# An unused tile of 64 bytes between the split weights and the tile x

### What does this kernel compute?

```python
def swiglu(x, w13, w2):
    a, g = jnp.split(x @ w13, 2, axis=-1)
    return (jax.nn.silu(a) * g) @ w2
...
    for e in range(N_EXPERTS):
        y = y + gate[..., e:e + 1] * swiglu(x, w13[e], w2[e])
```

### What does the change do?

One tile of 64 bytes for each partition is declared behind `w_lo` and used by nothing. `raw`, `w_hi` and `w_lo` keep their addresses; `x` and all tiles declared behind it begin 64 bytes later.

```diff
         raw = sb("raw", [P, RAW, UW])
         w_hi = sb("w_hi", [P, SPL, UW], F32R)
         w_lo = sb("w_lo", [P, SPL, UW], F32R)
+        sb("w_gap", [P, 16])
         x = sb("x", [P, TT, D])
         xT_hi = sb("xT_hi", [P, KC, S], F32R)
         xT_lo = sb("xT_lo", [P, KC, S], F32R)
```

### What does the profiler show before the change?

The page is one execution under the profiler, slowest core; times in us unless marked ns, Lnnn a source line. Parts: engine busy times, 40 slices in busy tenths (PEclk is TensorE's granted clock), DMA queues, the critical chain, the costliest instruction groups (busy, mean ns, idle before and its releaser), DMA issues.

```text
span 2230.8 us, 35000 instructions
## 1 busy us (share of the span) xinstructions
PE 2193.2 (98%) x13541; PEld 1940.1 (87%) x13541; DVE 1730.3 (78%) x1734; ACT 1333.5 (60%) x1226; POOL 267.0 (12%) x207
## 2 busy tenths in 40 slices
PE   8999999999999999999999999999999999999998
PEld 8899999989988888888888888787898999888997
DVE  5557544655788888888888888889788877798776
ACT  5644444464477777777777777676546444645444
POOL 2000000100000000000000000115293000590000
PEclk9999999999999999999999999999999999999999
DMA  9445655744599999999999999999733545434551
GB/s 294 149 134 172 207 187 188 239 128 149 189 329 365 373 379 372 377 366 380 370 379 367 379 367 379 354 371 378 237 115 131 190 170 199 143 124 163 177 198 46
DMA packets 309655, 569.57 MB, mean 255 GB/s; under 512 B 10322, under 2 KB 146244, under 8 KB 309488
## 3 DMA queue, kind: packets, MB, share of 16 engines
q1 hardware_dynamic: 303792, 548.53, 70.1%
q0 software_dynamic: 5776, 19.85, 2.8%
HBM read 562.56 MB, written 10.50 MB: 257 GB/s over the span
## 4 chain that ended last, share of the span: by engine, by line
PE 84%; POOL 5%; DVE 4%; ACT 2%; POOLq 2%; issue 1%; DVEq 1%; DMA 0%; ACTq 0%
PE ps L705 26%; PE ps L707 26%; PE ps L706 26%; POOL agT L687 3%; POOLq L686 2%; DVE w_lo L1883 2%; POOL tap L681 2%; PE ps L1147 1%; ACT w_hi L1450 1%; PE ps L921 0%; PE ps L756 0%; PE ps L913 0%; PE ps L1130 0%; PE ps L767 0%; DVE stat L2017 0%
## 5 line engine op out<-in xcount | busy, mean ns | idle before, releaser
L1883 DVE TENSOR_TENSOR w_lo<-raw,w_hi 128x2048 fp32r<-128x2048 f32 x518 | 1196.5, 2317 | 296.7 <-ACT w_hi L1450 292.9
L1450 ACT ACTIVATE w_hi<-raw 128x2048 fp32r<-128x2048 f32 x518 | 986.2, 1909 | 321.2 <-PE ps L707 313.0
L705 PE MATMUL ps<-xT_hi,w_hi 128*128 128x256 f32 (+1 forms) x1712 | 488.8, 286 | 6.3 <-DVE xT_lo L1914 3.5
L706 PE MATMUL ps<-xT_lo,w_hi 128*128 128x256 f32 (+1 forms) x1712 | 484.1, 283 | 0.0
L707 PE MATMUL ps<-xT_hi,w_lo 128*128 128x256 f32 (+1 forms) x1712 | 484.1, 283 | 0.0
L705 PE MATMUL ps<-w_hi,xg_hi 128*128 128x512 f32 x896 | 359.8, 402 | 3.6 <-DVE w_lo L1883 3.6
L707 PE MATMUL ps<-w_hi,xg_lo 128*128 128x512 f32 x896 | 353.6, 395 | 0.0
L706 PE MATMUL ps<-w_lo,xg_hi 128*128 128x512 f32 x896 | 353.4, 394 | 0.0
L705 PEld LDWEIGHTS ps<-xT_hi,w_hi 128*128 128x128 f32 (+1 forms) x1712 | 325.4, 190 | 11.9 <-issue 5.9
L706 PEld LDWEIGHTS ps<-xT_lo,w_hi 128*128 128x128 f32 (+1 forms) x1712 | 325.6, 190 | 1.5
L707 PEld LDWEIGHTS ps<-xT_hi,w_lo 128*128 128x128 f32 (+1 forms) x1712 | 325.5, 190 | 0.3
(11 more groups left out here) (488 smaller groups left out, 2633.0 us busy)
## 6 DMA issues: line engine op xcount, KB each, us to landing
raw<-in_exp_w SPq DMA_DIRECT2D x336, 1024.0 KB, 6.3
raw<-in_ffn_w_up SPq DMA_DIRECT2D x44, 1024.0 KB, 5.1
raw<-in_w_in SPq DMA_DIRECT2D x41, 1024.0 KB, 6.1
raw<-in_ffn_w SPq DMA_DIRECT2D x33, 1024.0 KB, 5.1
raw<-in_ffn_w_down SPq DMA_DIRECT2D x22, 1024.0 KB, 5.4
raw<-in_w_gate SPq DMA_DIRECT2D x16, 1024.0 KB, 8.6
raw<-in_w_out SPq DMA_DIRECT2D x8, 1024.0 KB, 4.8
raw<-in_w_o SPq DMA_DIRECT2D x6, 1024.0 KB, 5.5
```

The costliest lines, as they stand in the source:

```text
L705: pe.matmul(out, lhs[0], rhs[0], start=first, stop=False)
L706: pe.matmul(out, lhs[0], rhs[1], start=False, stop=False)
L1450: act.activation(w_hi[:, u.const % SPL, 0:width], raw[:, u.const % RAW, 0:width], ACT.Copy)\
L1883: dve.tensor_tensor(w_lo[:, u.const % SPL, 0:width], raw[:, u.const % RAW, 0:width], w_hi[:, u.const % SPL, 0:width].bitcast(F32), ALU.sub ...
```

### How fast was the old version?

| what | before |
|---|---|
| median of 3 runs | 2235.31 us (2234.79 to 2237.7) |
| the profiled execution, its own time | 2232.65 us |
| its span in the trace | 2230.8 us |
| TensorE matmul busy | 2193.2 us (98%) |
| VectorE busy | 1730.3 us (78%) |
| ScalarE busy | 1333.5 us (60%) |
| GpSimd busy | 267.0 us (12%) |
| DMA | 569.57 MB, mean 255 GB/s |

### Did it help?

Faster: a run takes 0.55% less time than it did.

| what | before | after |
|---|---|---|
| median | 2236.04 us (5 runs, 2234.79 to 2237.7) | 2223.47 us (5 runs, 2222.79 to 2225.78) |
| ratio to before | 1 | 0.9945, 95% interval 0.9931 to 0.996 |
| span of the profiled execution | 2230.8 us | 2222.9 us |

A forecast was written before the change was run, and what follows sets the result against it. The prediction took TensorE to bound the kernel nearly everywhere. Its terms were 0 us for PE, 0 for VectorE and ScalarE, and 0, give or take 3 us, for GpSimd, giving 2235 us, between 2227 and 2245.

The forecast's parts named there:

- TensorE sets the time: Whole kernel: TensorE bounds it nearly everywhere, 84% of the chain of waits, busy 1093 of 1100 us of the expert stage.
- the weight streams run back to back: Expert stage: 5362 matmuls take 1093 us, 204 ns each, with weight streams following one another directly.
- That the moved operand costs TensorE 0, because both remainders by 128 are there before already: Matmuls' moved operands: 0 us for PE, since loading h_hi or hT_hi takes 393 ns at either remainder.
- 0 for VectorE and ScalarE, about 0 for GpSimd: Moved activations: 0 us for VectorE and ScalarE; GpSimd's taps 0, give or take 3 us, as both operands move together.
- The strongest way to the other side: 5088 matmuls streaming xT: 3 ns slower each, 15.3 us, so 2250.6 us; chance 0.16 for slower by over 0.2%.

### Why was the prediction wrong?

**The main cause.** TensorE is busy in 98% of the span, and the distance between the starts of two of its matmuls depends on the difference of the starts of the loaded and the streaming operand modulo 256 bytes. Before, the activations xT and the split weights both began 128 bytes past a multiple of 256, a difference of 0, which is the slowest at 256 columns: 120 ns in the kernel and 119.8 to 120.0 ns in a kernel of matmuls alone, where no other engine works. In that kernel all pairs of starts from 0 to 448 bytes were tried, and neither start alone set the distance, but their difference. The 64 bytes made it 118 ns where xT streams, on 5088 matmuls, 10.6 us by the sums of distances, and 113 to 119 ns for most of the 1248 where xT is loaded, 2.1 us. Among the matmuls of 512 columns the same 64 bytes cost 7.1 us where hT is loaded (227 to 233 ns) and saved 4.3 us with xg and 0.5 us with h. With the 64 bytes ahead of everything, the weights too, the time was 2236.11 us, no change; with the 64 bytes only behind yM_lo it was 2233.56 us, no measurable change, both against 2235.28 us. Only the place of the early tiles (x, xT, yA, yM) against the weights carries the gain.

**TensorE sets the time.** This step was right: the other engines did the same work in the same time. In the two profiled executions TensorE was busy 12.2 us less and idle 4.3 us more, and the span fell by 8.0 us; the medians fell by 12.6 us. The reading beside it, that the weight streams run back to back, holds in that hardly any wait lies between them, but back to back is not one fixed distance. At 2.4 GHz 512 columns at one a cycle are 213.3 ns, and the distances were 227 to 233 ns. The Trainium skill, "TensorE: Matmul & The Clock Gate", section "Step-by-step: what each phase is for", says that throughput is purely as many cycles as columns, and puts about 2.5 ns on top from one matmul to the next. The measurement decides: here 14 to 20 ns come on top, and how many depends on the addresses.

**That the moved operand costs TensorE 0, because both remainders by 128 are there before already.** This is the step that failed. The remainders were right (hT and xg on multiples of 128, h 64 bytes past one), but a tile's own remainder by 128 is the wrong quantity. Shifting everything together changes it for all tiles and changed no distance; an unused tile of 128 bytes in place of 64 changes it for none, and the kernel took 0.9976 of its time before. Nor was the comparison a fair reading of the trace. It took mean durations of the first of three lines alone, 393 ns with h_hi and 393 ns with hT_hi, which are alike though the median distances of that line were 231 and 227 ns. The next line of the kernel before, which waits for nothing, shows three different durations for the three loaded tiles:

```profile
L706 PE MATMUL ps<-w_lo,xg_hi 128*128 128x512 f32 x896 | 353.4, 394 | 0.0
...
L706 PE MATMUL ps<-w_lo,hT_hi 128*128 128x512 f32 x536 | 209.0, 390 | 0.0
...
L706 PE MATMUL ps<-w_lo,h_hi 128*128 128x512 f32 x176 | 68.8, 391 | 0.0
```

The 4 ns between xg and hT, both on multiples of 128 bytes, were a sign that the remainder by 128 does not decide. The Trainium skill, "TensorE: Matmul & The Clock Gate", section "Step-by-step: what each phase is for", says that PE has two independent read ports, so that "Loading the next tile's weights doesn't steal SBUF read bandwidth from the running matmul". The measurement decides: with nothing else running, the distance still varied by 6.7 ns at 512 columns with the two starts. Whether bandwidth or something else is what the two reads share is not shown.

**0 for VectorE and ScalarE, about 0 for GpSimd.** Right: VectorE's rows on h and hT went from 693 and 692 to 692 and 694 ns, ScalarE's total from 1333.5 to 1333.7 us and GpSimd's from 267.0 to 265.4 us.

**The strongest way to the other side.** The forecast named the right group, the 5088 matmuls in which xT streams, as the one that could be slower, by 3 ns each or 15.3 us; it became faster by 2 ns each. That the size came near is luck: the 3 ns were the difference of two lines (286 and 283 ns) whose operands lie alike modulo 256, and of which only the first has waits, 6.3 us. The forecast took xT to begin on a multiple of 1024 bytes, and thought a shift could only spoil that. In fact xT begins 128 bytes past a multiple of 512, and so do the weights. Their being equally placed was the bad case. For this group itself no row of the kernel before had another placement to compare with, so it should have widened the range on both sides.

**What stays open.** Why an equal start is the best at 512 columns (227 ns) and the worst at 256 (120 ns), and why four pairs of difference 64 take 113.4 ns and others 117.8 ns, was not found out; something beyond the difference modulo 256 must play a part, since the pairs agree in that. In the kernel after, the three lines with xg have 232, 226 and 229 ns at the same difference, 192, for which the kernel of matmuls alone gives 229 ns. That the two reads disturb each other inside TensorE's path is argued from the table of pairs; which part of it waits was not seen. The kernel with only the early tiles moved was not run.

### What carries over to other kernels?

Where TensorE is busy in 98% of the span, the place of a tile against the tile it meets in a matmul is worth a look: 64 bytes moved 0.55% here, 128 bytes at the same place gave 0.24%, and 64 bytes behind the early tiles nothing that can be measured. Read distances between starts, not the mean duration of one line, and ask of each pair of operands for the difference of their starts, modulo 256 in these runs, since any insertion shifts all that is behind it and gains in one group can be paid back in another (here 7.1 us with hT against 10.6 us with xT). The sign is not the same for 256 and 512 columns, so a placement is chosen by shape.

### What did the runs show of the hardware?

- The distance between back-to-back float32r matmuls with a new 128x128 load each depends on loaded minus streaming start modulo 256 bytes: 227, 233, 232 and 229 ns for 0, 64, 128 and 192 at 512 columns; 120, 118, 119 and 118 ns at 256 columns, with four of 16 pairs of difference 64 at 113.4 ns.
- It does so with all other engines idle and almost no transfers (1 GB/s), at a granted clock of 1.00.
- Equal starts are the best case at 512 columns and the worst at 256.
- VectorE and ScalarE took the same time at both places: 693 and 692 ns for the same 512-column subtraction of VectorE before and after, 1333.5 and 1333.7 us for all of ScalarE's work.
